# First tile of a streaming encoder layer: three norm steps, one weight cast, the first weight loads and identity products change place

**Profile.** How to read it: one execution, slowest core, us unless ns; L and a number is a source line. 1 busy time by engine, 2 the same in 40 slices (tenths; PEclk the granted TensorE clock), 3 DMA queues, 4 the chain that set the end, 5 groups by cost and what they waited for, 6 DMA issues and landing times.

```text
span 1978.2 us, 34283 instructions; the slowest of 8 cores (1969.8 to 1978.2 us)
## 1 busy us (share of the span) xinstructions
PE 1926.7 (97%) x10334; PEld 908.6 (46%) x10334; DVE 1094.2 (55%) x2034; ACT 826.9 (42%) x1669; POOL 444.0 (22%) x877
## 2 busy tenths in 40 slices
PE   6899999999999999999999999999999999999998
PEld 3444554444454444444444544444444444444443
DVE  7664665755654752772575267347527726733542
ACT  4553544544544541551353056236315504622530
POOL 3343433433431210220121022012102202200100
PEclk9999999999999999999999999999999999999999
DMA  9766676786798961781565168348528716833421
GB/s 171 166 143 143 95 164 134 134 180 147 134 154 277 320 179 65 252 239 67 172 211 151 66 189 245 111 136 254 154 93 245 227 64 190 231 124 113 154 75 66
DMA packets 148309, 318.28 MB, mean 161 GB/s; under 512 B 72648, under 2 KB 74512, under 8 KB 148128
## 3 DMA queue, kind: packets, MB, share of 16 engines
q1 hardware_dynamic: 138752, 282.54, 47.6%
q0 software_dynamic: 9376, 33.56, 12.1%
HBM read 281.64 MB, written 77.34 MB: 181 GB/s over the span
## 4 chain that ended last, share of the span: by engine, by line
PE 89%; DMA 4%; DVE 2%; ACT 2%; issue 2%; POOL 0%; DVEq 0%; ACTq 0%; SPq 0%; POOLq 0%
PE RR L616 15%; PE GA L616 15%; PE GB L616 14%; PE GB L631 11%; PE RR L631 6%; PE GA L631 6%; PE GB L564 4%; PE GA L564 4%; PE GA L569 4%; PE GB L569 4%; DMA f_d<-po 3%; PE GA L582 1%; PE GB L582 1%; DMA xa<-xp 1%; PE PX L416 1%
## 5 line engine op out<-in xcount | busy, mean ns | idle before, releaser
L970 DVE SCALAR_TENSOR_TENSOR yc<-tmp,cvec,yc 128x512 f32<-128x512 f32 x256 | 192.3, 751 | 261.0 <-ACT yc L1204 260.9
L616 PE MATMUL RR<-hT,slab 128*128 128x512 bf16 x1408 | 320.0, 379 | 2.0 <-ACT po L1018 2.0
L616 PE MATMUL GA<-hT,slab 128*128 128x512 bf16 x1408 | 321.5, 380 | 0.0
L616 PE MATMUL GB<-hT,slab 128*128 128x512 bf16 x1280 | 290.9, 379 | 0.0
L1351 POOL COPY tmp<-halo_f 128x2 f32<-128x2 f32 x256 | 124.0, 485 | 465.1 <-DVE yc L974 465.1
L616 PEld LDWEIGHTS RR<-hT,slab 128*128 128x128 bf16 x1408 | 136.0, 98 | 163.2 <-issue 2.5
L616 PEld LDWEIGHTS GA<-hT,slab 128*128 128x128 bf16 x1408 | 136.5, 98 | 162.0 <-issue 2.1
L925 DVE TENSOR_SCALAR st_y<-st_y 128x1 f32<-128x1 f32 (+1 forms) x33 | 5.1, 154 | 340.9 <-ACT junk L1187 340.9
L616 PEld LDWEIGHTS GB<-hT,slab 128*128 128x128 bf16 x1280 | 123.6, 98 | 146.4
L974 DVE SCALAR_TENSOR_TENSOR yc<-tmp,cvec,yc 128x512 f32<-128x512 f32 x256 | 190.0, 742 | 0.8
L1173 ACT ACTIVATE qrot<-yc 128x512 bf16<-128x512 f32 x256 | 161.1, 629 | 17.0 <-DVE yc L974 16.9
(11 more groups left out here) (361 smaller groups left out, 3014.5 us busy)
## 6 DMA issues: line engine op xcount, KB each, us to landing
slab<-wug_d SPq DMA_DIRECT2D x256, 512.0 KB, 4.3
f_d<-po SPq DMA_DIRECT2D x32, 512.0 KB, 5.5
wug_d<-w_ug POOLq DMA_DIRECT2D x32, 512.0 KB, 6.6
xr<-xp SPq DMA_DIRECT2D x32, 512.0 KB, 6.9
x_d<-xr SPq DMA_DIRECT2D x32, 512.0 KB, 6.7
xr<-x_d SPq DMA_DIRECT2D x32, 512.0 KB, 4.1
yp<-xr SPq DMA_DIRECT2D x32, 512.0 KB, 2.6
xa<-xp SPq DMA_DIRECT2D x30, 512.0 KB, 5.7
```

What stands on the lines that cost most here:

```text
L616: x = e.matmul(pair[:, u * 512:(u + 1) * 512], lhsT=wugv[:, q % NWUG, u, k, :], rhs=hT[:, t % 2, :, k, :], start=(k == 0), stop=(k == 7))
L970: e.scalar_tensor_tensor(out=a, in0=up[:, 1:513], scalar=fwc(c, 1), in1=a, op0=ALU.mult, op1=ALU.add).then_inc(s_a1, 1)
```

**Old kernel.**

| | us |
|---|---|
| median of 3 runs | 1978.43 (1977.38 to 2301.87) |
| the profiled execution | 1979.76 |
| its span on the slowest core (6) | 1978.2 |
| spans of the 8 cores | 1969.8 to 1978.2 |
| TensorE busy on core 6 | 1926.7 (97%) |
| VectorE, ScalarE, GpSimd busy | 1094.2, 826.9, 444.0 |

**Computes.**

```
h   = RMSNorm(x);  p = h @ w_in  -> q | k | v | g | B | C | hc   (each 512 wide)
ret = silu(g) * HeadRMSNorm(retention(rot(q), rot(k), v))        (4 heads of 128, decayed carried state)
cnv = B * dwconv3_causal(C * hc)
x   = x + RMSNorm(concat[ret, cnv] @ w_out)
h   = RMSNorm(x)
f   = (gelu(dwconv3_causal(h @ w_up)) * (h @ w_gate)) @ w_down
x   = x + RMSNorm(f)
```

**Patch.** It moves entries of the tables for the first tile (the first tuple of each by_tile), adds products of the identity with itself on TensorE ahead of the first unit, and reorders GpSimd's first instructions.

- Next rows, block 1 of the four: mean from n = 18 to 19, power from 19 to 20, scaling from 19 to 22, transpose from 21 to 24. The loads of blocks 2 and 3 move from 24 and 25 to 25 and 26.
- The casts of w_out move from n = 26, 26, 28, 28 to 25, 25, 27, 27.
- TensorE runs 60 products 128x128 by 128x128 of the identity, ahead of pre_turn 0, and 36 behind each of pre_turn 0, 1 and 2. Their result, in a PSUM bank that is written anew later, is read by nothing.
- GpSimd no longer waits for x block 0; it issues the four k DMAs and the two v DMAs first and the powers of blocks 0 to 3 behind them.

```diff
-XLD = by_tile((9, 10, 24, 25), (0, 1, 9, 11))
+XLD = by_tile((9, 10, 25, 26), (0, 1, 9, 11))
-NRM = by_tile((17, 18, 30, 32), (3, 4, 9, 12))
-NPW = by_tile((18, 19, 31, 33), (4, 6, 11, 14))
-NSC = by_tile((18, 19, 31, 33), (5, 7, 11, 15))
-NTR = by_tile((20, 21, 31, 33), (9, 11, 16, 19))
+NRM = by_tile((17, 19, 30, 32), (3, 4, 9, 12))
+NPW = by_tile((18, 20, 31, 33), (4, 6, 11, 14))
+NSC = by_tile((18, 22, 31, 33), (5, 7, 11, 15))
+NTR = by_tile((20, 24, 31, 33), (9, 11, 16, 19))
-WCT = (26, 26, 28, 28)
+WCT = (25, 25, 27, 27)
...
+            def warm(count):
+                for _ in range(count):
+                    e.matmul(R0[:, 0:128], lhsT=ident, rhs=ident, start=True, stop=True)
+
             e.wait_ge(s_id, ID["ident"])
-            pre_turn(0)
-            pre_turn(1)
-            pre_turn(2)
+            warm(60)
+            for u in range(3):
+                pre_turn(u)
+                warm(36)
...
-            e.wait_ge(d_xa[0], 16)
             for a in range(4):
                 e.dma_start(out=slab[:, 0, 2 * a:2 * a + 2], in_=w_in[W_IN_GROUP[0]][:, 2 * a:2 * a + 2, :]).then_inc(d_slab[0], 16)
-                if a == 1:
-                    rsqrt(st_a, 0, 128, s_aa, s_pw)
+            load_slab(1)
+            rsqrt(st_a, 0, 128, s_aa, s_pw)
             rsqrt(st_a, 1, 128, s_aa, s_pw)
-            load_slab(1)
             rsqrt(st_a, 2, 128, s_aa, s_pw)
             rsqrt(st_a, 3, 128, s_aa, s_pw)
             load_slab(2)
```

**Predicted.** TensorE, busy 97% of the span, was taken to pace the kernel; 5.3 us from the tables plus 1.5 from the start gave 6.8 less, 1971.6 us, range 1968.0 to 1976.0.

**After the run.** About level: a run takes 0.21% less time than it did.

The changed kernel takes 1973.57 us (median of 15 runs, 1972.16 to 2281.77), the kernel before beside it 1978.16 (15 runs, 1976.66 to 2360.86): a ratio of 0.9979, 95% interval 0.997 to 0.9988. That is 4.6 us less where 6.8 were forecast. The profiled execution takes 1973.27 us, with 1971.7 us of span on the slowest core, again core 6.

The account below looks back on a forecast made before the run.

Parts of the forecast that it names:

- the start gives nothing: Rival: x rows 2.5 us later or products at the lower clock level, so no gain ahead of k1; 1973.1 us, chance 0.17.
- the part with the tables: First tile's retention up to f0: moved norm steps save 5.3 us (bounds 2.8 to 6), moved casts 0.
- the part with the start: Ahead of k1: early k and v issue plus identity products let k0 end 1.5 us earlier, despite later x rows.
- The norm steps of block 1: First tile's retention: later mean and scaling shorten TensorE's waits and keep its clock up; 5.3 us saved, bounds 2.8 and 6.
- The x rows' delay: At the start: k shares DMA with x, so the third transposes come 1.2 us later, bounds 0 and 2.5.
- The rival for the start, k traded against x: Early k issue only trades k against x on shared DMA engines, so the start gains nothing; 1973.1 us, chance 0.17.
- The identity products: Ahead of k0: they keep TensorE at the upper clock level, 36 costing 2.0 us and k0 taking 1.73.
- The casts: w_out's casts one unit up, ahead of f0: neutral, 0 us, bounds minus 0.3 to plus 0.5.
- GpSimd's queue blocked: Rival at the start: six DMAs issued first hold GpSimd and its powers back; slower, 1981.6 us, chance 0.05.

Follow-up runs that it names:

- e1: The changed kernel's tables with the start of the kernel before (no identity products, k held until x block 0 is in): 1972.17 us, ratio 0.9973.
- e3: The changed kernel without any identity products, k and v still issued at once: 1972.62 us, ratio 0.9978.
- e4: The changed kernel with GpSimd's old first instructions (k held until x block 0, v behind the power of block 1): 1971.82 us, ratio 0.9972.
- e5: e1 with the casts of w_out back at n = 26, 26, 28, 28: 1973.13 us, ratio 0.9976.
- e6: The changed kernel with one more, already fulfilled wait for x block 0 on GpSimd, behind the k and v issues: 1973.24 us, ratio 0.9976.

**Why the prediction was right, and where it was not.**

The time lies in the range forecast, at two thirds of the gain. It lies nearer to the rival "the start gives nothing" (1973.1) than to the forecast (1971.6): the part with the tables was right in its mechanism, the part with the start was not, and the range of 8 us held both. By its steps:

- **The norm steps of block 1**, forecast 5.3 us: 5.2 with the start left alone (e1), 3.2 of it waits and 2.0 the clock, forecast at 2.8 and 2.5. The wait for Pm went, one wait for ret_b stayed (1.1 in e1, 1.3 in after; forecast 1.1), the one for S fell from 1.0 to 0.6 (forecast minus 0.3), and the clock held at 1.00 behind waits of 0.6 and 1.3 us. f0 waited 1.0 in e1 and 1.6 in after where 1.3 were forecast. The name of the releaser is another (z, not the cast), as the casts now stand ahead of it.
- **The x rows' delay**, 1.2 us with bounds of 0 and 2.5: this is the term that failed. It was 2.3, of which 2.0 is the sharing (e3) and 0.3 the products. In the estimate q1 kept 0.15 to 0.19 MB/us once k is under way, which the trace bears out (0.39 MB in 2.5 us); the 1.1 MB taken as still to go, and thus 13.5 to 15 for the square of block 2, were too little: it came at 15.88, and between 6.3 and 15.8 us q1 had moved 1.47 MB. k's packets began only behind 7.5 us and not at 6.3, which by itself would have left x more time. With a delay of 1.2 and a gain of 1.5, on the mean of the cores, the third transposes would be at 19.7 and k1 at 24.0; they were at 20.8 and k1 at 25.6. By the forecast's own sum a delay of 2.3 leaves 0.4 of the 2.7 that it gave the start with x on time. The start gave nothing instead of 1.5; without k's early issue it gives 0.9 to 1.5 (e4 against e1 and before), but by another sum than the forecast's, with x on time and k0 held by the k slab. The rival for the start, k traded against x, had a chance of 0.17 and is what happened; DMA: Bandwidth & Descriptors of the Trainium skill (Issuing engines are not separate DMA queues) had been named for it, and the trace agrees, with 46.6% and 42.0% where q1 had 94.4%.
- **The identity products** behaved as forecast behind pre_turn 2 (2.24 us) and in k0, but the upper level, which the forecast took for all of them, failed in the middle: with x late TensorE idles for 4.36 us, and the group behind ran at 112 ns a product. As x decides, they bought nothing in this change (e3), and they buy 0.9 with x on time (e4 against e1).
- **The casts** at 0, bounds of minus 0.3 and plus 0.5: a gain of 0.3 to 0.4 (e1 against e5). The sum had left out the 0.35 us that VectorE idles ahead of b3's product.
- **What stood in no step**: 0.8 us on most cores, 0.7 on the mean, from VectorE's small operation behind GpSimd's addition and from the 0.17 us on GpSimd; the sum had 0.15 for that operation. Rows for it were there in the profile before, as the cast of S took 1.05 and 1.37 us at 63.71 and 72.98, which I had put at 0.7 as having no row, and on core 3 the small operation itself took 1.03 at 78.81.
- **GpSimd's queue blocked** by six DMAs: no, the first power came at 7.67 against 7.84.

Terms together, from one profile to the other: 5.2 less 0.7, less 0.1 for k1, is 4.4, as at f0, beside 4.5 in the medians of the table.

**What to carry to other kernels.**

An early issue of a load is no gift to what it shares the DMA engines with: ask which of the two transfers TensorE needs first, and hold the other back until that one is in. Judge idle time filled with dummy products by the first point at which both kernels have done the same work, not by the clock that the next unit gets. When an operation is off its usual duration by several times, look at the other engine's timeline for one that ends within two hundredths of it.

**What the runs showed of the hardware.**

- VectorE's operation on 128x4 elements of SBUF took 0.14 us when it began before GpSimd's addition of 128x512, also with both at 75.58 (e6), and 1.03 to 1.27 when it began 0.02 us or more behind, ending within 0.02 of the addition. The cast of 128x512 took 0.43 alone and, on core 6, 1.05 to 1.43 beside an addition.
- One wait that is already fulfilled, at GpSimd's start, took away the 0.17 us of "issue" some fifty microseconds later, and with it moved the meeting on all eight cores by the few hundredths that decide (57.1 to 56.4 from k1 to f0).
- All cores of the kernel before had a wait of 2.1 us and one of 1.4 to 1.6 behind it, and yet the granted clock fell on seven of them (0.50 to 0.74 from 70 to 75 us) and stayed at 1.00 on core 1. No run here shows what decides it.
- Products of 128 columns took 60 ns at the upper level (36 in 2.17, tail included) and 112 at the lower (36 in 4.04); a group that begins at the lower and rises within it took 3.04.
